# Down projection of an MLP: seven half-size block products in place of eight in 14 of 18 token groups

### What is the reference?

```python
def _mlp(h, g, w_up, w_down):      # D_MODEL = 1024, D_FF = 4096
    xn = _rmsnorm(h, g)
    a = jax.nn.relu(jnp.einsum('btd,df->btf', xn, w_up))
    return jnp.einsum('btf,fd->btd', a * a, w_down)
# per layer: hp = hp + mixer(hp);  hp = hp + _mlp(hp, ln2[l], w_up[l], w_down[l])
```

### What does the change do?

In 14 of the 18 groups (all but the first three of layer 0 and the first of layer 1) two quarters of the hidden rows are taken together, and their part of the down projection becomes a 2 by 2 block product: two halves of hidden rows by two halves of output rows by two halves of the group's tokens. It is computed by seven products of half-width (`w` = half the tokens) with 5 sums of activation blocks (VectorE, `activation_sum`, into three buffers `s`) and 5 sums of weight blocks. The weight sums of a layer are made once, from the f32 weights, in 16 portions during group 2 (layer 0) and group 9 (layer 1) (`load_prep`, `weight_sums`, `keep_prep`), and kept in DRAM as `dn_sum`. Each product unit `pm` has two halves of 256 output rows; a unit is 16 matmuls of half the tokens, needs a weight piece of its own, and its PSUM bank is added to or subtracted from up to four blocks of `h`. All weight pieces share one ring of seven buffers. The planner gets the costs of the new steps, and does not fit in a step that needs VectorE while its model of VectorE is over 4 us behind TensorE. The handling of the scores' mask is the same as before.

```diff
-WR = 4
+WR = 7
 NP = 16
+SEVEN = (3, 4, 5, 6, 7, 8, 10, 11, 12, 13, 14, 15, 16, 17)
+PREP = (2, 9)
...
+SUM_OF = (1, 2, 3, 4, 6)
+SUMS_AT = (1, 3, 4, 5, 6)
+WEIGHTS_OF = (("sum", 3), ("sum", 0), ("raw", 2), ("raw", 4), ("sum", 1), ("sum", 4), ("sum", 2))
...
+            step = 16 / 30 if g.seven else 0.5
+            self.slot = 8 * o - 8 if o % 2 == 0 else 16 * (o // 2) - 8 + (18 if g.seven else 16) * step
+            mine = len(self.pend)
+            for j in range(8):
+                self.unit(("up", 8 * o + j), step)
+                if g.seven and o % 2:
+                    self.beside_up(o // 2, j, step)
+                else:
+                    while len(self.pend) > mine * (7 - j) // 8:
+                        self.product_or_dn(step)
+                    if o == 0:
+                        self.slot += step
+            if not g.seven:
+                self.pend = [("dn", 8 * o + c) for c in range(8)]
+            elif o % 2:
+                self.pend = [("pm", o // 2, m, a) for m in range(2, 7) for a in range(2)]
...
+    def beside_up(self, p, j, step):
+        if j == 0:
+            self.put(("sm", p, 0, 0))
+        if j in (1, 3):
+            self.unit(("pm", p, 0, j // 2), step)
+        if j == 5:
+            self.unit(("pm", p, 1, 0), step)
+        if j == 6:
+            self.put(("sm", p, 1, 0))
+        if j == 7:
+            self.put(("sm", p, 1, 1))
+            self.put(("sm", p, 2, 0))
+            self.unit(("pm", p, 1, 1), step)
+            self.put(("sm", p, 3, 0))
...
+        for n in range(WR, len(self.pieces)):
+            pos = at[self.pieces[n - WR][1]] + 1
+            if self.pieces[n][0][0] == "s":
+                pos = max(pos, at["pc", self.groups[self.pieces[n][0][1] // 2].l, 15] + 2)
+            extra.append((pos, 1, ("lw", n)))
+        for l in range(L):
+            for i in range(16):
+                before = at["pm", 2 * PREP[1] - 1, 6, 1] + 1 if l else at["pc", l, 0] - 24
+                extra.append((at["pc", l, i - 1] + 1 if i > 1 else before, 2, ("pl", l, i)))
+                extra.append((at["pc", l, i] + 1, 2, ("pk", l, i)))
...
+    sum_d = dt_tmp("dn_sum", [L, 2, 2, 5, 128, 2048], BF16)
...
-    wup_t = sbn("wup", WR, [128, 8, 256], BF16)
-    wdn_t = sbn("wdn", WR, [128, 8, 256], BF16)
+    w_t = sbn("w", WR, [128, 8, 256], BF16)
+    s_t = sbn("s", 3, [128, 8, 256], BF16)
...
+    def room(e, n):
+        if n >= WR:
+            u = use[plan.pieces[n - WR][1]][0]
+            e.wait_ge(FULL[u.bank], u.k + 1)
+            if n - WR in plan.kept:
+                e.wait_ge(D_KEPT[n % WR], plan.kept[n - WR])
+    def width(g):
+        return (g.n - g.c0) // 2
+    def prep_at(i):
+        return i // 8, i // 4 % 2, i % 4
+    def prep_q(i):
+        return s_t[i % 2][:].rearrange("p k n -> p (k n)").rearrange("p (q n) -> p q n", q=4)
+    def prep_o(i):
+        return s_t[2][:].rearrange("p k n -> p (k n)").rearrange("p (b q n) -> p b q n", b=2, q=2)[:, i % 2]
+    def prep_kept(e, l):
+        for b in range(2):
+            e.wait_ge(D_PQ[b], 128 * (l + 1))
+            e.wait_ge(D_PO[b], 128 * (l + 1))
...
+        def product(p, m, a):
+            g = groups[p // 2]
+            u, w = use["pm", p, m, a][0], width(g)
+            landed(pe, ("s", p, m, a))
+            if a == 0 and m in (0, 5):
+                for i in (6, 7):
+                    free(use["up", 16 * p + (8 if m else 0) + i][0])
+            if a == 0 and m in SUM_OF:
+                pe.wait_ge(V_SUM, 6 * plan.nth_seven[p] + (2 if m == 2 else SUMS_AT[SUM_OF.index(m)]))
+            claim(u)
+            if m in SUM_OF:
+                x = s_t[(5 * plan.nth_seven[p] + SUM_OF.index(m)) % 3][:, :, 0:w]
+            else:
+                x = aT_t[0][:, :, 0:w] if m == 0 else aT_t[1][:, :, w:2 * w]
+            for c in range(2):
+                for k in range(8):
+                    if m == 2 and a == c == 0 and k == 6:
+                        pe.wait_ge(V_SUM, 6 * plan.nth_seven[p] + 3)
+                    r = pe.matmul(ps_t[u.bank][:, c * w:(c + 1) * w], lhsT=weights(("s", p, m, a))[:, k, c * 128:(c + 1) * 128],
+                                  rhs=x[:, k, :], start=(k == 0), stop=(k == 7))
             r.then_inc(FULL[u.bank], 1)
...
-            if i == 0 and U >= 16:
-                filled(use["dn", U - 9][0])
+            p = U // 16 - 1
+            if i == 0 and p >= 0:
+                if groups[p // 2].seven:
+                    filled(use["pm", p, 5 if U // 8 % 2 else 0, 1][0])
+                    act.wait_ge(V_SUM, 6 * plan.nth_seven[p] + (6 if U // 8 % 2 else 5))
+                else:
+                    filled(use["dn", U - 9][0])
...
+        def add_product(p, m, a):
+            g = groups[p // 2]
+            u, w = use["pm", p, m, a][0], width(g)
+            filled(u)
+            x = ps_t[u.bank][:, 0:2 * w].rearrange("p (c t) -> p c t", c=2)
+            early, late = slice(g.c0, g.c0 + w), slice(g.c0 + w, g.c0 + 2 * w)
+            def into(c, t, op):
+                y = h_t[g.slot][:, c:c + 2, t]
+                return dve.tensor_tensor(out=y, in0=y, in1=x, op=op)
+            if m in (2, 3):
+                y = h_t[g.slot][:].rearrange("p (d c) t -> p d c t", d=2)[:, :, 2 * a:2 * a + 2, late if m == 2 else early]
+                r = dve.tensor_tensor(out=y, in0=y, in1=x.unsqueeze(1).to_broadcast([128, 2, 2, w]), op=ALU.add)
+            elif m == 0:
+                into(2 * a, early, ALU.add)
+                r = into(2 * a, late, ALU.subtract)
+            elif m == 1:
+                r = into(2 * a, late, ALU.subtract)
+            elif m == 4:
+                into(4 + 2 * a, early, ALU.add)
+                r = into(2 * a, late, ALU.add)
+            elif m == 5:
+                into(4 + 2 * a, late, ALU.add)
+                r = into(4 + 2 * a, early, ALU.subtract)
+            else:
+                r = into(4 + 2 * a, early, ALU.subtract)
+            r.then_inc(FREE[u.bank], 1)
+        def activation_sum(p, k, part):
+            g = groups[p // 2]
+            w = width(g)
+            before = plan.sum_before(p, k, 3)
+            if before and part == 0:
+                filled(use[before][0])
+            if k == 0 and p == plan.sevens[0]:
+                prep_kept(dve, 0)
+            if k == 0 and g.l == 1 and groups[p // 2 - 1].i == PREP[1] and p % 2 == 0:
+                prep_kept(dve, 1)
+            u = use["up", 16 * p + (7 if k == 0 else 13 if k == 1 and part == 0 else 15)][0]
+            dve.wait_ge(FREE[u.bank], u.k + 1)
+            ks = slice(0, 8) if k != 1 else slice(0, 6) if part == 0 else slice(6, 8)
+            b11, b12 = aT_t[0][:, ks, 0:w], aT_t[0][:, ks, w:2 * w]
+            b21, b22 = aT_t[1][:, ks, 0:w], aT_t[1][:, ks, w:2 * w]
+            x, y, op = ((b11, b12, ALU.add), (b12, b22, ALU.subtract), (b21, b11, ALU.subtract), (b11, b22, ALU.add), (b21, b22, ALU.add))[k]
+            out = s_t[(5 * plan.nth_seven[p] + k) % 3][:, ks, 0:w]
+            dve.tensor_tensor(out=out, in0=x, in1=y, op=op).then_inc(V_SUM, 1)
+        def weight_sums(l, i):
+            n = 8 * l + i // 2
+            dve.wait_ge(D_PL[i % 2], 16 * (n + 1))
+            if n:
+                dve.wait_ge(D_PO[i % 2], 16 * n)
+            a21, a11, a22, a12 = [prep_q(i)[:, j] for j in range(4)]
+            dve.tensor_tensor(out=prep_o(i)[:, 0], in0=a21, in1=a22, op=ALU.add)
+            dve.tensor_tensor(out=prep_o(i)[:, 1], in0=a11, in1=a12, op=ALU.add)
+            dve.tensor_tensor(out=a21, in0=a11, in1=a21, op=ALU.subtract)
+            dve.tensor_tensor(out=a11, in0=a11, in1=a22, op=ALU.add)
+            dve.tensor_tensor(out=a22, in0=a22, in1=a12, op=ALU.subtract).then_inc(V_PREP, 1)
...
+        def load_weights(n):
+            key = plan.pieces[n][0]
+            room(pool, n)
+            src = (w_up if key[0] == "u" else w_dn)[0, key[1] % NP]
+            pool.dma_start(out=w_t[n % WR][:].rearrange("p k n -> p (k n)"), in_=src).then_inc(C_W[n % WR], 16)
+        def load_prep(l, i):
+            n = 8 * l + i // 2
+            if n:
+                pool.wait_ge(D_PQ[i % 2], 16 * n)
+            if l and i < 2:
+                u = use["pm", 2 * PREP[1] - 1, 6, 1][0]
                 pool.wait_ge(FULL[u.bank], u.k + 1)
-                if ("su", p - WR) in plan.dma:
-                    pool.wait_ge(D_SUP[p % WR], plan.dma["su", p - WR])
-            pool.dma_start(out=wup_t[p % WR][:].rearrange("p k n -> p (k n)"), in_=w_up[0, p % NP]).then_inc(landed_up(p), 16)
-
...
+            r, a, j = prep_at(i)
+            pool.dma_start(out=prep_q(i), in_=w_dn[l, 8 * r + a:8 * r + a + 7:2, :, j * 512:(j + 1) * 512].rearrange("q p n -> p q n")).then_inc(D_PL[i % 2], 16)
...
+        def load_weights(n):
+            key = plan.pieces[n][0]
+            room(sp, n)
+            if key[0] == "s":
+                p, m, a = key[1:]
+                l, r = groups[p // 2].l, p % 2
+                kind, j = WEIGHTS_OF[m]
```

(129 more changed lines are left out.)

134 lines of the change are left out of this document (71 added, 63 removed).

### What did one profiled run look like?

One profiled execution on the slowest core, in us unless ns is written; L12 is line 12 of the kernel. 1 busy time (PEld: TensorE's weight loads), 2 busy tenths in 40 slices (PEclk: granted clock), 3 DMA queues, 4 the chain that ended last, 5 costly groups with the idle time before them and its releaser, 6 DMA issues.

```text
span 2656.6 us, 49459 instructions; the slowest of 8 cores (2649.2 to 2656.6 us)
## 1 busy us (share of the span) xinstructions
PE 2585.2 (97%) x14690; PEld 1294.9 (49%) x14690; DVE 1385.5 (52%) x3157; ACT 1404.2 (53%) x3394; POOL 743.1 (28%) x910
## 2 busy tenths in 40 slices
PE   5799999999999999999999999999999999999998
PEld 2455444444444445454555544444444444445564
DVE  4464635454553636454546464554646465554632
ACT  4555545454554545454555555655646464555543
POOL 3334231323222131423231322324232232313321
PEclk8999999999999999999999999999999999999999
DMA  8688977574756758589655444353545334354654
GB/s 155 119 132 150 215 185 218 151 207 131 196 143 151 209 163 208 156 196 240 195 162 169 149 146 133 120 181 124 173 128 160 130 126 140 127 175 143 180 177 149
DMA packets 158304, 432.38 MB, mean 163 GB/s; under 512 B 25760, under 2 KB 57632, under 8 KB 157216
## 3 DMA queue, kind: packets, MB, share of 16 engines
q1 hardware_dynamic: 132944, 358.61, 42.1%
q0 software_dynamic: 24672, 70.53, 17.7%
q10 hardware_dynamic: 432, 0.09, 0.0%
HBM read 446.33 MB, written 78.77 MB: 198 GB/s over the span
## 4 chain that ended last, share of the span: by engine, by line
PE 89%; DVE 3%; issue 3%; POOL 2%; DMA 2%; ACT 1%; DVEq 0%; POOLq 0%; ACTq 0%; SPq 0%
PE ps_all L930 32%; PE ps_all L916 32%; PE ps_all L1107 8%; PE ps_all L982 6%; PE ps_all L970 4%; PE ps_all L1038 2%; POOL s_acc L1747 2%; PE ps_all L1025 1%; PE ps_all L1084 1%; DMA s_win<-w_in 1%; DVE s_stat L1578 1%; PE ps_all L993 1%; DMA s_wup<-w_up 1%; DMA s_vc<-cv 0%; PE ps_all L960 0%
## 5 line engine op out<-in xcount | busy, mean ns | idle before, releaser
L916 PE MATMUL ps_all<-s_x,s_wup 128*128 128x512 bf16 (+2 forms) x4608 | 1013.1, 362 | 8.2 <-DVE s_x L1468 4.6
L930 PE MATMUL ps_all<-s_aT,s_wdn 128*128 128x512 bf16 (+2 forms) x4608 | 1010.3, 362 | 6.1 <-DVE s_h L1639 5.4
L1639 DVE TENSOR_TENSOR s_h<-s_h,ps_all 128x512 f32<-128x512 f32 (+2 forms) x720 | 460.9, 643 | 891.4 <-PE ps_all L930 711.2
L1357 ACT ACTIVATE ps_all<-ps_all 128x512 f32<-128x512 f32 (+2 forms) x576 | 317.3, 551 | 733.3 <-PE ps_all L916 733.0
L930 PEld LDWEIGHTS ps_all<-s_aT,s_wdn 128*128 128x128 bf16 x4608 | 443.2, 98 | 467.1 <-issue 32.9
L916 PEld LDWEIGHTS ps_all<-s_x,s_wup 128*128 128x128 bf16 x4608 | 442.9, 98 | 464.2 <-issue 34.0
L1747 POOL TENSOR_TENSOR s_acc<-s_acc,s_sq 128x512 f32<-128x512 f32 (+2 forms) x262 | 310.8, 1186 | 289.3 <-ACT s_sq L1251 272.0
L1361 ACT ACTIVATE s_aT<-ps_all 128x512 bf16<-128x512 f32 (+2 forms) x576 | 324.0, 563 | 54.9 <-ACT ps_all L1357 3.0
L1251 ACT ACTIVATE s_sq<-s_h 128x512 f32<-128x512 f32 (+2 forms) x360 | 210.8, 593 | 205.8 <-DVE s_h L1639 119.3
L1107 PE MATMUL ps_all<-s_mix,s_wout 128*128 128x512 bf16 (+2 forms) x1152 | 239.1, 363 | 2.2 <-ACT s_wout L1225 1.6
L1747 POOL TENSOR_TENSOR s_acc<-s_sq 128x512 f32<-128x512 f32 (+2 forms) x44 | 52.1, 1183 | 613.2 <-ACT s_sq L1251 613.2
(11 more groups left out here) (162 smaller groups left out, 1826.9 us busy)
## 6 DMA issues: line engine op xcount, KB each, us to landing
s_wup<-up_bf SPq DMA_DIRECT2D x248, 512.0 KB, 4.2
s_wdn<-dn_bf SPq DMA_DIRECT2D x248, 512.0 KB, 4.8
s_wup<-w_up POOLq DMA_DIRECT2D x40, 512.0 KB, 9.9
s_wdn<-w_dn POOLq DMA_DIRECT2D x40, 512.0 KB, 10.6
s_h<-xT SPq DMA_DIRECT2D x40, 256.0 KB, 6.1
h_mid<-s_h SPq DMA_DIRECT2D x40, 256.0 KB, 11.2
s_h<-h_mid SPq DMA_DIRECT2D x40, 256.0 KB, 4.6
yT<-s_h SPq DMA_DIRECT2D x20, 512.0 KB, 3.9
```

What stands on the lines that cost most here:

```text
L916: r = pe.matmul(ps_t[u.bank][:, 0:g.n - g.c0], lhsT=wup_t[p % WR][:, k, (i % 2) * 128:(i % 2) * 128 + 128], rhs=x[:, k, g.c0:g.n], start=( ...
L930: r = pe.matmul(ps_t[u.bank][:, 0:g.n - g.c0], lhsT=wdn_t[p % WR][:, fc, (c % 2) * 128:(c % 2) * 128 + 128], rhs=aT_t[S // 8 % 2][:, fc, 0 ...
L1357: act.activation(out=x, in_=x, func=AF.Relu).then_inc(A_RL, 1)
L1639: dve.tensor_tensor(out=h, in0=h, in1=ps_t[u.bank][:, 0:g.n - g.c0], op=ALU.add).then_inc(FREE[u.bank], 1)
```

### What were the times without the change?

| before | |
|---|---|
| median of 3 runs | 2657.78 us (2657.44 to 2657.9) |
| span of the profiled execution, slowest core | 2656.6 us |
| spans of the 8 cores | 2649.2 to 2656.6 us |
| TensorE busy (PE) | 2585.2 us, 97% |
| VectorE (DVE), ScalarE (ACT), GpSimd (POOL) busy | 1385.5 us (52%), 1404.2 us (53%), 743.1 us (28%) |
| share of PE in the chain of waits that ends last | 89% |
| granted TensorE clock | 0.99 of full speed, mean |
| moved by DMA | 432.38 MB, mean 163 GB/s |

### What happened to the run time?

The kernel now needs 7.9% more time.

The change takes 2870.32 us, the median of 4 runs, where the kernel before takes 2657.61 us: ratio 1.0789, 95% interval 1.0765 to 1.0812, slower by 7.9%. The ratio leaves out one of the four runs, 2937.53 us, in which one die of the chip ran at a lower clock; by the ratio the change takes 2867 us. The forecast was faster, 2608 us, with a range of 2568 to 2655.

The account below looks back on a forecast made before the run. The prediction took TensorE to bound the kernel in every stage where the change acts. It summed 2658 - 90 (fewer matmuls) + 15 (bank releases, ring) + 30 (weight sums) = 2613 us, and said 2608 for overlapping waits, range 2568 to 2655.

Parts of the forecast that it names:

- the price of the weight sums: Groups 2 and 9, DMA and VectorE: making both layers' weight sums, called the dear part, put at 30 us, mostly in group 2.
- 76 us of DMA time for a layer: Stage of group 2: 18.9 MB more at 249 GB/s take 76 us, on top of 118 in a stage of 150.
- 44 us of overrun in group 2: Slower case, chance 0.13: DMA there runs the full 44 us over, other waits cost 4 us in 14 groups: 2668 us.
- 30 us for both layers: Amount entered for both layers' weight sums, with converting loads of 10.6 us per 512 KB and two alternating buffers.
- 249 GB/s when full: DMA rate used to price the weight sums' traffic, from 197 GB/s at 0.79 busy.
- The sum on TensorE: Down projection: seven products for eight save 6.9 us in ten groups, 5.2 in four, together 90 us, all on the path.
- 15 us for bank releases and the shorter ring: All groups in all: VectorE's added work fits but delays bank releases; with the shorter weight ring, 15 us.
- 28 us of sums in a group: VectorE's activation sums: per half of a group, five sums of 2048 elements at most 2.8 us each; it fits.
- The 5 us that it took off for waits that overlap: Last step, whole kernel: some waits will overlap, so the summed 2613 us became 2608.

### Why was the prediction wrong?

**The main cause is the DMA traffic that makes the weight sums, in two stages in which the DMA engines had too little time free.** The sums are made in group 2 for layer 0 and in group 9 for layer 1; a stage runs from a group's first up matmul to the next group's. With the making of the sums left out the kernel took 2744 us in place of 2867 (both by their ratios to the kernel before): 124 us, 71 of them in group 2 and 44 in group 9 by the stages of the traces. With all the loads and stores kept but no engine waiting for them while they moved it took 2865 us, and TensorE then waited for ordinary weight pieces, which landed after 19.8 us in place of 5.5. So it is the transfers and not the waits around them. In the stage of group 2 the DMA engines were busy for 0.73 of 153 us, 112 us, and after the change for 0.97 of 226, 219 us: the sums cost 107 us of them where 41 were free, 66 too many, and the stage grew by 73. In group 9 they cost some 95 us (0.91 of 198 against 0.55 of 154 without the sums) where 69 were free. There the stage is 44 us longer than without the sums, more than the 26 us over: the first portion was asked for 29 us after the stage began, when group 8 had left the buffers, so that not all of the free time could be used.

**The step that failed most is the price of the weight sums.** The prediction saw this traffic, put it at 76 us of DMA time for a layer, named 44 us of overrun in group 2 as the way to lose, and then entered 30 us for both layers, less than its own overrun of one. Measured: 124 us, four times the 30. The 76 us were too few as well, against 107 and 95. They came from one average rate, 249 GB/s when full, though 8.4 of the 18.9 MB are converted from f32 to bf16. In group 2 of the kernel before, the converting queue wrote 7.96 MB in 0.321 of 153 us, 162 GB/s by its share of the DMA engines, and the plain queue moved 21.0 MB in 0.408, 337 GB/s; at these two rates the 18.9 MB are 83 us. The rest is that the sums' transfers ran slower. In group 9, where nothing else is converted, their loads wrote 8.39 MB in 8448 packets, about 1 KB each, in 0.322 of 197 us: 132 GB/s. In group 2 the queue's growth, from 7.96 MB in 49 us of the DMA engines to 16.40 in 124, is 113 GB/s. The converting loads of the kernel before had 3.6 KB to a packet (7.96 MB in 2199). How much of the lower rate is the packets and how much the full stage was not tested.

**The sum on TensorE was nearly right.** 90 us were forecast from 32 down units becoming 28 units of the same time; the matmuls' own steps fell by 82 us. A product unit took 1.75 us at 512 tokens for the 1.73 expected, and 1.32 at 384 for 1.30: 0.02 us in each of 28 units in 14 groups are the missing 8 us. The Trainium skill's page "TensorE: Matmul & The Clock Gate", section "Back-to-back issue gap", has columns / 2.4 + 2.5 ns from one matmul to the next for a matmul by itself at full clock, which is 109 ns at 256 columns and 82.5 at 192, so that twice as many matmuls of half the width pay the 2.5 ns twice. The trace agrees, in streams of matmuls too (1.75 and 1.32 us / 16 are 109 and 82.5 ns). For streams the section has about 131 ns at 512 columns; here a down unit's 8 matmuls took 1.73 us, 216 ns each, and the measurement decides.

**"15 us for bank releases and the shorter ring" was far too small, and on the wrong line.** Bank releases: with one add for a product unit in place of up to four blocks the kernel gained 8 us, within the uncertainty. The activation sums: 48 us in all, since the products wait for them and for the adds that stand behind them in VectorE's order (27 us of TensorE's waits at the products with the sums, 2 without), and this with VectorE only 0.68 busy in a plain group (106.5 of 156 us). The prediction counted VectorE's load, 28 us of sums in a group where 12 were measured, and found that it fits, which was true and beside the point. The stream of pieces, 28 down pieces a group for 16: 43 us, measured with all products on one resident piece and a ring of six. By the stages of the two traces 47 us of it lie in groups 3 to 8 of layer 0, where DMA was 0.60 to 0.65 busy before (480 to 630 and 676 to 833 us), and only 8 in layer 1, where it was 0.47; the ring of six took 13 back in groups 1 and 2.

**What stays open.** From the kernel before, minus 82 us of work, plus 124, 48 and 43, is 2791 us; 2867 were measured by the ratio. Of the other 76 us, 13 are that shorter ring of six, which the change does not have. The rest, some 63 us, was not taken apart by a run: with both kinds of sums and the stream away it is still there. The trace of that run names candidates: TensorE's waits for ScalarE's squares (22 us, 1 before the change) and for GpSimd's part of the norms (16 us, 5 before), in an order that sets eight up units beside only four products. The order itself was not tried alone. Part of every amount above is the clock that falls after stalls: matmul steps of about twice their full-clock time, nearly all at a granted clock of 0.5 (1.2 GHz), cost 9 us before, 54 in the change, 37 without the weight sums and 20 without sums and stream.

The forecast's direction failed because all its costs were sized as small corrections on a saving that was certain: 82 us came in, 289 us of stalls came with it. The 5 us that it took off for waits that overlap had no row behind them.

### What carries over to other kernels?

Before a product is made cheaper in matmuls, price what feeds it: seven products with sums took 14 weight pieces for every 8 before, and the preparation alone needed 107 us of DMA time in a stage with 41 us free. Where a stage's DMA is 0.73 busy, work out added transfers at the rate of their own kind and packet size (here 113 to 132 GB/s for converting ones in packets of about 1 KB, 162 for larger ones, 337 for plain ones), compare with the free time of that stage, and enter all that is over. And that an engine is only two thirds busy does not make its new steps free: here 12 us of sums a group, on which TensorE's next products wait, cost 3 to 4 us a group.

### What did the hardware show that was not expected?

VectorE's sums of two bf16 tiles in SBUF take longer while GpSimd adds. The five sums of one portion and what GpSimd did at that time, in the kernel after (start us, us, engine, what):

```profile
606.03 0.42 DVE L1879 TENSOR_TENSOR s_s<-s_s 128x512 bf16<-128x512 bf16 x1 [7.12 <-DMA s_s<-w_dn]
606.37 1.49 DVE L1880 TENSOR_TENSOR s_s<-s_s 128x512 bf16<-128x512 bf16 x1
607.78 1.48 DVE L1881 TENSOR_TENSOR s_s<-s_s 128x512 bf16<-128x512 bf16 x1
609.18 0.82 DVE L1882 TENSOR_TENSOR s_s<-s_s 128x512 bf16<-128x512 bf16 x1
609.93 1.38 DVE L1883 TENSOR_TENSOR s_s<-s_s 128x512 bf16<-128x512 bf16 x1
...
604.88 4.09 POOL L1997 TENSOR_TENSOR s_acc<-s_acc,s_sq 128x512 f32<-128x512 f32 x3
```

The same instruction takes 0.42 us, or 1.49 while GpSimd runs its additions; the sums then start 1.41 us apart, the pace of GpSimd's additions. Of the 160 such sums, the 134 that took under 0.48 us had GpSimd at work (DMA issues not counted) for 3% of their time on average, the 10 from 0.5 to 1 us for 73%, the 16 over 1 us for 83%. That the one holds up the other is read from this coincidence; no run took GpSimd's additions away. Undisturbed, an activation sum of 2048 elements took 1.21 us, 0.59 ns for each element, where the adds in f32 from PSUM took 681 ns for 512, 1.33 ns for each. The Trainium skill's page "VectorE: DVE Perf Modes", section "Mode 2×_1P — pack two bf16 into one 32-bit read", says that two packed bf16 values are worked on in a cycle, for sums of two tensors too, and the undisturbed durations agree with that.
